# The root of the mean square moved from the inputs of the first products to their sums

**Profile.** One profiled execution on the slowest core, in us unless ns is written; L12 is line 12 of the kernel. 1 busy time (PEld: TensorE's weight loads), 2 busy tenths in 40 slices (PEclk: granted clock), 3 DMA queues, 4 the chain that ended last, 5 costly groups with the idle time before them and its releaser, 6 DMA issues.

```text
span 1481.7 us, 19963 instructions
## 1 busy us (share of the span) xinstructions
PE 1407.6 (95%) x7897; PEld 856.9 (58%) x7897; DVE 435.8 (29%) x819; ACT 230.1 (16%) x504; POOL 90.4 (6%) x176
## 2 busy tenths in 40 slices
PE   4899999799999999999999999999999999999995
PEld 3688888688888844544544544445445444454442
DVE  5979999310100311211211212112112111121012
ACT  4534344200000100000000000000000000000013
POOL 4123332200000000000000000000000000000000
PEclk9999999999999999999999999999999999999998
DMA  9159788469435378999999999999999999999993
GB/s 238 39 132 191 148 196 194 111 213 391 136 114 204 135 280 344 423 425 427 424 425 428 423 429 425 425 430 425 426 427 423 430 425 425 428 424 424 415 423 108
DMA packets 136518, 479.84 MB, mean 324 GB/s; under 512 B 44992, under 2 KB 100384, under 8 KB 103040
## 3 DMA queue, kind: packets, MB, share of 16 engines
q1 hardware_dynamic: 114352, 451.32, 77.5%
q10 hardware_dynamic: 17472, 17.93, 4.0%
q0 software_dynamic: 4640, 9.87, 3.6%
HBM read 471.48 MB, written 7.59 MB: 323 GB/s over the span
## 4 chain that ended last, share of the span: by engine, by line
PE 65%; DMA 28%; DVE 3%; SPq 2%; issue 1%; ACT 1%; POOL 0%; DVEq 0%; POOLq 0%; ACTq 0%
DMA arena<-in_moe_w_down 25%; PE bank L1122 19%; PE bank L1148 14%; PE bank L1035 13%; PE bank L830 7%; PE bank L1078 2%; PE bank L1093 2%; PE bank L950 1%; DVE arena L1255 1%; PE bank L902 1%; PE bank L1201 1%; PE bank L840 1%; PE bank L911 1%; DMA arena<-in_s_w_in 1%; PE bank L942 1%
## 5 line engine op out<-in xcount | busy, mean ns | idle before, releaser
L1122 PE MATMUL bank<-arena 128*64 128x512 f32 x2048 | 447.8, 595 | 4.5 <-issue 2.9
L1122 PEld LDWEIGHTS bank<-arena 128*64 128x64 f32 x2048 | 149.5, 137 | 287.6 <-issue 285.6
L1148 PE MATMUL bank<-arena 128*64 128x512 f32 x960 | 209.3, 594 | 17.1 <-DMA arena<-in_moe_w_down 17.1
L1659 DVE TENSOR_TENSOR arena<-arena,bank 128x512 f32<-128x512 f32 x120 | 82.6, 688 | 440.4 <-PE bank L1093 440.4
L1035 PE MATMUL bank<-arena 128*128 128x256 f32 x896 | 196.8, 380 | 0.0
L1035 PEld LDWEIGHTS bank<-arena 128*128 128x128 f32 x896 | 169.2, 190 | 22.4
L1148 PEld LDWEIGHTS bank<-arena 128*64 128x64 f32 x960 | 70.3, 137 | 145.6 <-issue 145.4
L830 PE MATMUL bank<-arena 128*128 128x272 f32 x512 | 149.2, 414 | 1.8 <-DVE arena L1375 1.6
L1078 PE MATMUL bank<-arena 128*128 128x128 f32 x1024 | 119.7, 275 | 0.0
L1078 PEld LDWEIGHTS bank<-arena 128*128 128x128 f32 x1024 | 116.9, 192 | 0.8 <-issue 0.8
L1093 PE MATMUL bank<-arena 128*128 128x256 f32 x480 | 116.0, 392 | 0.0
(11 more groups left out here) (199 smaller groups left out, 864.1 us busy)
## 6 DMA issues: line engine op xcount, KB each, us to landing
arena<-in_moe_w_gate SPq DMA_DIRECT2D x64, 2048.0 KB, 18.9
arena<-in_moe_w_up SPq DMA_DIRECT2D x64, 2048.0 KB, 23.4
arena<-in_moe_w_down SPq DMA_DIRECT2D x64, 2048.0 KB, 26.0
arena<-in_s_w_glu SPq DMA_DIRECT2D x14, 2048.0 KB, 13.3
arena<-in_s_w_in ACTq DMA_DIRECT2D x6, 2048.0 KB, 10.2
arena<-k_dram POOLq DMA_DIRECT2D x128, 64.0 KB, 4.0
arena<-in_s_w_in SPq DMA_DIRECT2D x2, 2048.0 KB, 11.3
arena<-in_s_w_glu ACTq DMA_DIRECT2D x2, 2048.0 KB, 12.3
```

The costliest lines, as they stand in the source:

```text
L1122: last = pe.matmul(bank[j % 2][SL * i:SL * i + SL, :], xg[:, KT // 2 * half + k, SL * (j % 2):SL * (j % 2) + SL], gu_slot((2 * g + i) % 8) ...
L1148: last = pe.matmul(bank[4 + c % 2][SL * i:SL * i + SL, :], hid[i][:, f, :], dn_slot(u % 8)[:, f % 2, 512 * c:512 * c + 512], start=(f == 0 ...
L1659: dve.tensor_tensor(two_k, two_k, bank[6 + k % 2][:, :], ADD).then_inc(s_acc, 1)
```

**Old kernel.**

| what | us |
|---|---|
| median of 3 runs (1484.94 to 1486.92) | 1485.16 |
| the profiled execution | 1483.47 |
| its span | 1481.7 |
| TensorE busy | 1407.6 (95%) |
| VectorE busy | 435.8 (29%) |
| ScalarE busy | 230.1 (16%) |

**Task.**

```python
def rms_norm(h, g):
    return h * lax.rsqrt(jnp.mean(h * h, axis=-1, keepdims=True) + RMS_EPS) * g

def s5_mixer(h, w_in, ...):
    u = h @ w_in                      # 272 tokens x 2048 channels, h is rms_norm(x, norm_mix)
    ...                               # scan over the tokens, with u as its input
    y = y + d_skip * u
    z = gelu(y)
    vg = z @ w_glu
    return vg[:, :2048] * sigmoid(vg[:, 2048:])

h = h + s5_mixer(rms_norm(h, norm_mix), ...)
h = h + hier_moe(rms_norm(h, norm_ffn), ...)
```

**Patch.** ScalarE writes each transposed block twice: as it is (`hT`), and times the channel's weight (`hsT`). The squares of x come behind these copies, the root behind eight of the stacks. The meta columns of `hsT` are written by VectorE. The product u is now that of unnormalized x, and VectorE multiplies its sums by the root of each token (`u_scaled`) where ScalarE copied them before; ScalarE takes the skip term from that result. The product of tile 0 stands ahead of the stacks, and the products of tiles 1 and 2 have other small products between their steps.

```diff
+        rs_u = s5b(T)
...
+            pool.wait_ge(s_sq, 3)
...
-            act.wait_ge(s_stat, 1)
-            for t in range(3):
-                act.wait_ge(s_h[t], 16 * (4, 4, 1)[t])
-                junk = hsT.rearrange("p k t -> p (k t)")[0:TR[t], 0:D]
-                act.activation(junk, h_nat[0:TR[t], t, :], ACT.Square,
-                               accum_out=stat3[0][0:TR[t], t:t + 1]).then_inc(s_sq, 1)
-                act.wait_ge(s_sq, t + 1)
-
             act.wait_ge(s_ang, 1)
             act.activation(small[5], small[4], ACT.Sin, scale=TWO_PI).then_inc(s_trig, 1)
             act.activation(small[6], small[4], ACT.Sin, scale=TWO_PI / 2).then_inc(s_trig, 1)
 
-            act.wait_ge(s_rs, 1)
-            act.activation(stat3[2], stat3[1], ACT.Sqrt).then_inc(s_root, 1)
+            act.wait_ge(s_gainsc, 1)
             for k in range(KT):
                 act.wait_ge(s_hps, k + 1)
-                act.activation(hT[:, k, :], bank[k % 4][:, 0:T], ACT.Copy).then_inc(s_hev, 1)
-
-            def u_copy(m, j):
-                act.wait_ge(s_u, m + 1)
+                act.activation(hT[:, k, :], bank[k % 4][:, 0:T], ACT.Copy).then_inc(s_hres, 1)
+                act.activation(hsT[:, k, :].rearrange("p (s c) -> p s c", s=L)[:, :, MC:C],
+                               bank[k % 4][:, 0:N].rearrange("p (s c) -> p s c", s=L),
+                               ACT.Copy, scale=g_mix[:, k:k + 1]).then_inc(s_hev, 1)
+
+            act.wait_ge(s_stat, 1)
+            for t in range(3):
+                act.activation(h_nat[0:TR[t], t, :], h_nat[0:TR[t], t, :], ACT.Square,
+                               accum_out=stat3[0][0:TR[t], t:t + 1]).then_inc(s_sq, 1)
+
+            def d_times_u(m, j):
+                act.wait_ge(s_uev, m + 1)
                 act.activation(z_of(m).rearrange("p (s c) -> p s c", s=L),
-                               bank[j % 2][:, 0:T].rearrange("p (s c) -> p s c", s=L)[:, :, MC:C],
+                               u_sb[j % 2].rearrange("p (s c) -> p s c", s=L)[:, :, MC:C],
                                ACT.Copy, scale=d_skip[:, bass.ds(m, 1)]).then_inc(s_du, 1)
-                need(act, s_uout, (m - 1) * 16)
-                act.activation(u_sb[j % 2], bank[j % 2][:, 0:T], ACT.Copy).then_inc(s_uev, 1)
...
             for place in range(8):
                 stack_copy(place)
-            u_copy(0, 0)
+            act.wait_ge(s_rs, 1)
+            act.activation(stat3[2], stat3[1], ACT.Sqrt).then_inc(s_root, 1)
             for place in range(8, 16):
                 stack_copy(place)
             act.wait_ge(s_rho, 4)
@@ -659,12 +659,13 @@
             act.wait_ge(s_bce, 16)
             b_slice(0, 0)
             b_slice(1, 1)
-            u_copy(1, 1)
+            d_times_u(0, 0)
             k_copy(0, 0)
             gt_copy(0)
             sines(0, 0)
+            d_times_u(1, 1)
             s_copy(0)
-            u_copy(2, 2)
+            d_times_u(2, 2)
             k_copy(1, 1)
             gt_copy(1)
...
-                        u_copy(m + 3, j + 3)
+                        d_times_u(m + 3, j + 3)
...
-            pe.wait_ge(s_diag, 3)
-            pe.wait_ge(s_gainsc, 1)
-            for t in range(3):
-                last = pe.matmul(bank[7][:, TO[t]:TO[t] + TR[t]], ones_a[0:TR[t], :], diag[0:TR[t], t, 0:TR[t]],
-                                 start=True, stop=True)
-            last.then_inc(s_rsrow, 1)
             pe.wait_ge(s_n4, 4)
             for i in range(4):
                 last = pe.transpose(bank[6][:, P * i:P * i + P], nat4[:, i].rearrange("p a n -> p (a n)"), ident)
             last.then_inc(s_n4t, 1)
             pe.wait_ge(s_hev, KT)
+            pe.wait_ge(s_gev, MC)
+            u_product(0, 0, 0, 1)
             pe.wait_ge(s_cneg, 2)
             stacks(0, 8)
-            pe.wait_ge(s_gev, KT + MC)
-            u_product(0, 0, 0, 1)
             pe.wait_ge(s_bc, 1)
             stacks(8, 16)
-            u_product(1, 1, 0, 1)
-            pe.wait_ge(s_bce, 16)
             pe.wait_ge(s_rho, 4)
...
-            k_product(0, 0)
+            def root_rows():
+
+                pe.wait_ge(s_diag, 3)
+                for t in range(3):
+                    last = pe.matmul(bank[7][:, TO[t]:TO[t] + TR[t]], ones_a[0:TR[t], :], diag[0:TR[t], t, 0:TR[t]],
+                                     start=True, stop=True)
+                last.then_inc(s_rsrow, 1)
+
+            def during_u1(k):
+                if k == 3:
+                    root_rows()
+                if k == 9:
+                    k_product(0, 0)
+
+            u_product(1, 1, 0, 1, during_u1)
             g_transpose(0)
-            u_product(2, 2, 1, 1)
-            for g in range(GT):
-                s_product(0, 0, g)
+            u_product(2, 2, 1, 1, lambda k: s_product(0, 0, k - 8) if k >= 8 else None)
             turn_s(0)
             k_product(1, 1)
             g_transpose(1)
...
+            dve.wait_ge(s_gainsT, 1)
+            dve.tensor_copy(gains, bank[7][:, 0:3 * KT]).then_inc(s_gainsc, 1)
...
-            dve.wait_ge(s_stat, 1)
-            dve.wait_ge(s_sq, 3)
-            mean_of_squares()
             dve.wait_ge(s_trig, 2)
...
-            dve.wait_ge(s_gainsT, 1)
-            dve.tensor_copy(gains, bank[7][:, 0:3 * KT]).then_inc(s_gainsc, 1)
-            inverse_root(1)
-            dve.wait_ge(s_const, 1)
-            for t in range(3):
-                dve.tensor_scalar(diag[0:TR[t], t, 0:TR[t]], ident[0:TR[t], 0:TR[t]], rs[0:TR[t], t:t + 1], None,
-                                  MUL).then_inc(s_diag, 1)
...
-            rs_row = flat(t1)
-            dve.wait_ge(s_rsrow, 1)
-            step(dve.tensor_copy(rs_row, bank[7][:, 0:T]))
-            dve.wait_ge(s_gainsc, 1)
-            for k in range(KT):
-
-                dve.wait_ge(s_hev, k + 1)
-                dve.scalar_tensor_tensor(out=hsT[:, k, :].rearrange("p (s c) -> p s c", s=L)[:, :, MC:C],
-                                         in0=hT[:, k, 0:N].rearrange("p (s c) -> p s c", s=L),
-                                         scalar=g_mix[:, k:k + 1],
-                                         in1=rs_row[:, 0:N].rearrange("p (s c) -> p s c", s=L),
-                                         op0=MUL, op1=MUL).then_inc(s_gev, 1)
-            step(dve.tensor_tensor(hT[:, :, N:T], hT[:, :, N:T],
-                                   rs_row[:, N:T].unsqueeze(1).broadcast_to((P, KT, META)), MUL))
-            for c in range(MC):
-                dve.tensor_tensor(hsT.rearrange("p k (s c) -> p k s c", s=L)[:, :, :, c],
-                                  hT[:, :, N + L * c:N + L * c + L],
-                                  g_mix.unsqueeze(2).broadcast_to((P, KT, L)), MUL).then_inc(s_gev, 1)
...
             tt(b_nat[:, 0], b_raw[:, 1], cib, MUL)
+            dve.wait_ge(s_hev, KT)
+            for c in range(MC):
+                dve.tensor_tensor(hsT.rearrange("p k (s c) -> p k s c", s=L)[:, :, :, c],
+                                  hT[:, :, N + L * c:N + L * c + L],
+                                  g_mix.unsqueeze(2).broadcast_to((P, KT, L)), MUL).then_inc(s_gev, 1)
             tt(b_nat[:, 1], b_raw[:, 0], crb, MUL)
             tt(b_nat[:, 1], b_nat[:, 1], b_nat[:, 0], SUB)
             tt(b_nat[:, 0], b_raw[:, 0], cib, MUL)
             tt(b_nat[:, 2], b_raw[:, 1], crb, MUL)
             tt(b_nat[:, 2], b_nat[:, 2], b_nat[:, 0], ADD)
             dve.tensor_scalar(b_nat[:, 0], b_nat[:, 2], -1.0, None, MUL).then_inc(s_bc, 1)
-
+            dve.wait_ge(s_stat, 1)
+            dve.wait_ge(s_sq, 3)
+            mean_of_squares()
+
+
+            def u_scaled(m, j):
+
+                dve.wait_ge(s_u, m + 1)
+                need(dve, s_uout, (m - 1) * 16)
+                need(dve, s_du, m - 1)
+                dve.tensor_tensor(u_sb[j % 2], bank[j % 2][:, 0:T], rs_u, MUL).then_inc(s_uev, 1)
...
             step(dve.memset(pow_re[:, 0, :], 1.0))
             dve.memset(pow_im[:, 0, :], 0.0).then_inc(s_pow, 1)
+            inverse_root(1)
+            dve.wait_ge(s_const, 1)
+            for t in range(3):
+                dve.tensor_scalar(diag[0:TR[t], t, 0:TR[t]], ident[0:TR[t], 0:TR[t]], rs[0:TR[t], t:t + 1], None,
+                                  MUL).then_inc(s_diag, 1)
             dve.wait_ge(s_pow, 1)
-            dve.wait_ge(s_bce, 16)
+            dve.wait_ge(s_bce, 8)
...
                         w_rest(m + 2, j + 2)
                         g_of(m + 2)
+                    if not (last and j >= 1):
+                        u_scaled(m + 3, j + 3)
                     if not (isinstance(m, int) and m < 2):
                         y_add(m - 2, j + 2)
 
             dve.wait_ge(s_kz, 16 * 2)
             w_turned(0)
             w_rest(0, 0)
+            dve.wait_ge(s_rsrow, 1)
+            rs_rows = rs_u.rearrange("p (s c) -> p s c", s=L)
+            begin(dve.tensor_copy(rs_rows[:, :, MC:C], bank[7][:, 0:N].rearrange("p (s c) -> p s c", s=L)))
```

(10 more changed lines are left out.)

**Outcome.** About level: a run takes 0.28% less time than it did.

The kernel with the change took 1480.68 us (median of 8 runs, 1478.40 to 1482.61), the kernel before 1485.05 us (8 runs, 1480.19 to 1486.92). The ratio is 0.9972, with a 95% interval of 0.9962 to 0.9981, so the change gained 4.4 us (2.8 to 5.6).

A forecast was written before the change was run, and what follows sets the result against it. The prediction held that other engines feed TensorE until the tile loop and TensorE bounds each tile after it. A loop start at 77.6 us instead of 82.40 gains 4.8 us, giving 1480.4 us, range 1477.0 to 1483.8.

The forecast's parts named there:

- the first product start near 34 us: Ahead of the tile loop: unbroken transposes to about 29.9 us, then small steps, start the first product near 34, 8 us earlier.
- sixteen stack copies on ScalarE: After the first product: sixteen stacks at 7.25 us per eight, plus a 1.5 us square root, keep TensorE until about 56.
- the length of the first product: Ahead of the loop: the sum from 34 us to about 56 leaves this product its length of before, 7.6 us.
- a smaller doubt: Granted clock: it fell to 0.87 between 70 and 80 us and may fall elsewhere; no size given.
- the forecast start of the loop (77.6): Ahead of the loop: second product ends near 64.5 us, third near 75, and the tile loop starts at 77.6.
- its 4.8 us at the loop's start: At the start of the tile loop: 4.8 us gained, with the loop starting at 77.6 us instead of 82.40.
- 0.44 us more per tile on VectorE: In the loop: absorbed by VectorE's 1.06 us wait; without that slack, sixteen tiles cost 7 us and the time is 1487.4.
- TensorE sets the pace from the loop on: From the loop to the end: TensorE bounds each tile of about 12.7 us, so an earlier loop moves the end one for one.

**Why the prediction was right on the time, and where its steps missed.**

**The main cause.** The inverse root no longer stands between TensorE and its products. TensorE does the same work ahead of the tile loop before and after, so what the change can gain there is idle time and slow clock. Before, VectorE stood between TensorE and its products: it multiplied the inputs by the inverse root, and everything behind that (state matrices, powers, w and g) came later for it. TensorE waited 6.6 us for VectorE in four places between 31 and 83 us, and the third product, behind a wait of 2.82 us, took 9.19 us. With the inverse root applied to the sums, and squares, stacks and small products in their old places, TensorE waited 1.2 us for VectorE there, and the third product took 7.50 us. With this step alone the kernel took 1477.28 us against 1484.81, a gain of 7.5 us. With the whole change it took 1480.68 against 1485.05, a gain of 4.4 us. The new order thus gave back some 3 us. The intervals of the two gains overlap (5.0 to 11.6 us on 4 runs, and 2.8 to 5.6), but the start of the tile loop tells the same, 75.71 us against 79.05.

**Where it was given back.** The forecast had seen most of this: it let the first product start near 34 us (34.12 measured, 42.17 before), and then had sixteen stack copies on ScalarE with the square root among them hold TensorE until about 56 (56.95 measured). Before, eight of these copies were done while VectorE worked. With them left there, the first product started at 41.35 and yet the second at 53.66. The square root with its table load stood in that chain: with it moved ahead of the copies, the stretch between the first two products took 11.90 us instead of 13.77. A second part is the first product, which ran at the lower clock (the next paragraph). As an estimate, these 1.87 us and the 1.56 us by which the first product is longer (9.06 against 7.50) make up the whole difference at the second product: 56.95 - 1.87 - 1.56 = 53.52, against the 53.66. The small products between the steps have no part that the times show: with them put back behind the products the kernel took 1481.22 us, 0.5 us more than with the whole change and within the spread. The stacks alone, or the squares alone, were not put back in any run, so their shares stay open.

**The term that was mis-sized.** The step of the forecast that failed is the length of the first product: its sum, from 34 us to about 56, leaves the product its length of before, 7.6 us. It took 9.06, because TensorE's clock was still at its lower level when it began. Its matmuls up to 36.5 us have a median of 657 ns, those behind them one of 392 ns. Where the profile of the kernel before gives a granted clock of 0.56 and then 0.50, at 69 to 72 us, the same matmul shows 661 ns. The clock had not fallen in the 2.96 us for which TensorE stood still ahead of the product; it had not risen yet. The transposes ahead of that idle time show 421 ns, and the same form shows 272 ns at full clock. In the kernel before it was no different, but there the first eight stacks stood ahead of the product and took the slow stretch: 421 ns until 38 us, 273 ns from 38.4, and the product began at 42.17 at full clock. There the slow stretch cost nothing, as TensorE waited 1.60 us for VectorE behind these stacks. With ten further products of the identity, of no use to the result, put into the 2.96 us, these took the slow stretch, and the first product took 7.50 us. The lower clock had been named in the forecast only as a smaller doubt, for other places.

The durations, first after the change at 34 to 36.8 us, then before it (the product at 68.8 to 72.5 us, the stacks at 35 to 38 and at 38.4 to 41 us; min/median/max in ns, first and last start in us):
```profile
L831 PE MATMUL bank<-arena x6: 657/657/790, 34.1 to 36.5; 128*128 128x272 f32 x6
```
```profile
L830 PE MATMUL bank<-arena x9: 415/661/661, 68.9 to 72.3; 128*128 128x272 f32 x9
L855 PE MATMUL bank<-arena x15: 421/421/421, 35.0 to 38.0; 128*128 128x128 f32 x15
L855 PE MATMUL bank<-arena x18: 272/273/421, 38.0 to 40.3; 128*128 128x128 f32 x18
```
This 1.5 us is as large as the difference between the forecast start of the loop (77.6) and the measured one (79.05), but it isn't the whole account. The first product started 0.1 us late; from its end to the second's start it took 0.6 us less than forecast; and from there to the loop 0.5 us more, 0.33 of it in the second product's first eight matmul records at the lower clock, behind a wait of 1.71 us for ScalarE. With the 2.96 us filled the loop started only 0.54 us earlier. The gain at the loop was 3.35 us and not 4.8.

The Trainium skill ("TensorE: Matmul & The Clock Gate", "What's actually happening") says that the array's clock is set by how busy it has been of late, with 1.2 and 2.4 GHz as its levels, and that one kernel shows different numbers of slow matmuls from run to run. The traces agree, as far as one execution of each kernel can: the same product took 9.06, 9.97 and 10.26 us in the three kernels that start it behind the 2.96 us, and its matmuls became short at 37.3, 39.8 and 39.4 us.

**In the loop.** The forecast said that 0.44 us more per tile on VectorE would be absorbed. It was: a tile takes 12.73 us before and after, and VectorE's wait for TensorE shrank from 1.06 to 0.72 us in the second tile. What it missed is a wait near the end of the loop. There ScalarE takes the skip term only from VectorE's result, and its first two gelu calls come behind that. The timeline of TensorE, before and then after, shows the wait:
```profile
248.65 1.10 PE L950 MATMUL bank<-arena 128*128 128x256 f32 x4 [0.38 <-ACT arena L674]
```
```profile
245.86 1.10 PE L955 MATMUL bank<-arena 128*128 128x256 f32 x4 [1.36 <-ACT arena L675]
```
The wait for gelu grew from 0.38 to 1.36 us, and the lead of 3.35 us stands at 2.79 here. Every profiled execution with scaled sums shows it, at 1.35 or 1.36 us, the one with the scaling alone too. It does not reach the end: in all of them TensorE stops more than 20 us later and waits for a transfer, and where that wait ends the lead is 3.08 us (276.91 - 273.83):
```profile
276.91 1.93 PE L911 MATMUL bank<-arena 128*32 128x128 f32 x32 [5.68 <-DMA arena<-k_dram]
```
```profile
273.83 1.93 PE L904 MATMUL bank<-arena 128*32 128x128 f32 x32 [4.16 <-DMA arena<-k_dram]
```

**From the loop to the end.** The forecast held that TensorE sets the pace from the loop on, so that an earlier loop moves the end one for one. In size this holds within what can be measured: 3.35 us at the loop's start lie inside the 2.8 to 5.6 us of the times. But the last tile ends behind the wait for a transfer just shown, not behind TensorE's own work. In the two profiled executions the lead of 3.08 us shrinks by 0.9 us in the clock behind that wait, to 2.2, and 1.9 us arrives at the end; where the last 0.2 to 0.3 goes was not followed up. Windows before and then after: us, TensorE busy (x instructions), granted clock, share of DMA, GB/s.
```profile
277.00:280.00 3.00, 3.00 (x35) 0.50 0.15 24
280.00:283.00 3.00, 3.00 (x14) 0.88 0.26 63
```
```profile
274.00:277.00 3.00, 3.00 (x35) 0.50 0.15 24
277.00:280.00 3.00, 3.00 (x10) 0.59 0.27 66
280.00:283.00 3.00, 3.00 (x15) 1.00 0.14 21
```
With time lost counted as 1 minus the clock, that is 3 x 0.50 + 3 x 0.12 = 1.9 us before and 3 x 0.50 + 3 x 0.41 = 2.7 us after. One profiled execution of each can't say how often this falls so. That is why the runs' medians, and not the two profiles, give the size of the gain. That the forecast of 1480.4 us lies 0.3 us from the measured 1480.68 is in part luck: its 4.8 us at the loop's start were 1.45 too many for the profiled execution, and why the medians show 4.4 us where the loop started 3.35 us earlier stays open.

**What to carry to other kernels.**

A factor that is constant along the contraction belongs on the sum: it takes a chain of reductions and roots off the way to the first product, for one multiplication where a copy stood already. But an early first product is worth little by itself: with the squares, the root, the first eight stacks and the small products left in their old places it started 7.2 us later, and the kernel was some 3 us faster. Read a planned order by where the second and third product start, and look at what TensorE does while its clock is still low. Here the product lost 1.56 to 2.76 us to it when it came first (9.06 to 10.26 against 7.50); when the stacks came first, TensorE waited for VectorE behind them anyway.

**What the runs showed of the hardware that was not expected.**

- The granted clock of the profile is 1.00 at 34 to 36 us after the change, though the matmuls there have the length of the lower level (657 ns against 392 ns). The clock records of that trace begin only at 37.1 us of the span, and the matmuls become short then, at 37.3. It is so in all six traces: the first record lies at 33.6 to 39.6 us, within 0.2 us of the first short matmul, and every matmul of 128 by 128 that ends ahead of it takes 417 ns or more, against 272 at full clock. So where the table of the kernel before shows 1.00 for 20 to 30 us and for most of 30 to 40, the matmuls show the lower level, and their length has to be read instead.
- TensorE's transposes of x ran 13.4 us without a pause after the change (16.74 to 30.12), and the clock did not rise: each matmul of 128 by 128 among them took 421 ns or more, from the first to the last. It rose at 37.1 us, within the first product; before the change at 38.4, within the first eight stacks; with the ten added products at 33.6, within these.
- A wait of 1.71 us, in a stretch where TensorE also paused 0.2 us ahead of most stacks, was followed by the lower clock: 54 to 56 us show 0.55 and 56 to 57 us show 0.50. In the kernel with the square root moved away the wait was gone, and 50 to 60 us show 1.00.
- The square root cost ScalarE 1.42 us between two stack copies (50.94 to 52.36): 1.28 of table load and 0.20 of its own, partly overlapped. The Trainium skill ("ScalarE: Activation LUTs", "What ACT_TABLE_LOAD costs") gives 1283 ns for the load, with which the trace agrees, and a drain of some 1380 ns more for a switch of sets, of which it shows nothing: the root starts 0.01 us behind the load. Here the measured 1.42 us decides. No load follows for the copies behind the root; by the same page's section "Table sets: the hidden batching unit" copy is in every set, and the trace agrees.
